# Twenty-seven matmuls of zeros in three early waits of TensorE

## The chip, the cores and the metric

The kernel runs on one NeuronCore of a Trainium2 chip. The metric is the device time of one execution in microseconds (us); lower is better. Engines are called by the profile's names: PE is TensorE (PEld its weight loads), DVE is VectorE, ACT is ScalarE, POOL is GpSimd, SP is SyncE, which here only issues DMAs. The profile gives the clock that TensorE was granted as a share of full speed: 1.00 is 2.4 GHz and 0.50 is 1.2 GHz.

## What is computed

One inference step of a two-layer backbone on 384 tokens (256 latent, 128 context) of width 1024, all in float32. What matters here is how a layer begins: the conditioning vectors go through a projection that yields shifts and scales, and the tokens are normalized and modulated by them before the combined input projection.

```python
mod = jax.nn.silu(cond) @ w_mod + b_mod
sh1, sc1, g1, sh2, sc2, g2 = [m[:, None, :] for m in jnp.split(mod, 6, axis=-1)]
h = _rmsnorm(x, g_mix) * (1 + sc1) + sh1
qa, ka, va, qc, kc, vc, u, gb, gc, pv, gates = _project(h, w_in, ...)
```

After that come two kinds of attention, a short convolution and a pooling, their gated merge, an output projection, and a feed-forward block. Weights are read once from device memory.

## The kernel before, in words

Tokens lie along the free axis (384 columns), channels along the partitions (8 chunks of 128 for the width of 1024). Every large product is made of units: 128 output channels by 384 tokens, one bank of the accumulator memory each (`bank`, a ring of four). Each float32 operand is split in two parts of a type that TensorE multiplies in one pass, so that a unit takes three matmuls of 384 columns for each chunk (lines 774 to 776 in `product`). ACT casts the high part of the weights (`w_hi`, line 1088), DVE subtracts it from the raw weights (`w_lo`, line 1350). For the activations ACT writes `h_hi` (line 1262) and DVE `h_lo` (line 1355).

Each engine has its own instruction queue, written out in order; semaphores tie them together. At the very start, TensorE's queue holds in this order:

- a wait for the tokens, which three DMAs of ACT's queue bring in (`tok`, line 1281), then 24 transposes of them (line 966) into the ring of banks, which DVE copies out to `x` (line 1665) one chunk of three transposes at a time. ACT squares each chunk (line 1291) and POOL sums the squares (lines 1762, 1765);
- transposes of the conditioning vectors and of small parameter vectors, each with a DVE step between (lines 968 to 976, DVE lines 1666 to 1680);
- four steps (`for j in range(4)`), each of which takes two slabs of the modulation weights: `mod_matmul` twice (line 845, 8 small-output matmuls of 256 columns in the program, 16 instructions in the trace), then `mod_turn` twice (line 851), with an ACT copy between (line 1299). DVE turns the result into shift, scale and gain (lines 1441, 1443, 1599) and normalizes the chunks that they belong to (lines 1607, 1612, 1355);
- in step 0, after the turns, `statistics` (lines 828, 829: the mean squares), and `broadcast` (line 836: the reciprocal root of them, which POOL computes at line 1802, spread over the partitions). Then the first part of `three_units` follows: the products of the first three units with chunks 0 and 1, 18 matmuls. Steps 2 and 3 have 18 such products each, and the last 18 follow.

SP issues the loads of small vectors, of the modulation weights (`start_w`, `mod_w`, line 680) and of the weight slabs (`raw`, line 708) in that order; the last two of the eight modulation loads wait until a slot has been read. Weight slabs four and later wait for DVE's split of the slab that held the slot.

POOL's queue begins with a memset of `exponent` (line 1804 in the profile) and then waits for squares. `h_lo` is not written before DVE's first `h_lo` subtraction, and its chunks 6 and 7 not before the last step.

Of the kernel before, what the change touches and what calls it, by code (L numbers as in the profile page):

```python
# [26 lines left out]
P = 128  # L27
F32 = mybir.dt.float32
# [316 lines left out]
def program(nc, io, sizes):  # L345
    with ExitStack() as ctx:
# [4 lines left out]
        def place(name, shape, dt=F32, at=None):  # L351
            nonlocal top
            size = (2 if dt == mybir.dt.bfloat16 else 4) * int(np.prod(shape[1:]))
            size = (size + 31) // 32 * 32
            if at is None:
                at, top = top, top + size
            place.end = at + size
            return nc.alloc_sbuf_tensor_at(name, shape, dt, offset=at)
# [7 lines left out]
        h_lo = place("h_lo", [P, DC, T], F32R)  # L366
# [101 lines left out]
        def psum(name, shape):  # L468
            return ctx.enter_context(nc.psum_tensor(name, shape, F32))

        bank = psum("bank", [P, RING, 512])
# [3 lines left out]
        def signal(name, per_layer, before=0, step=1):  # L475
            return Signal(ctx.enter_context(nc.semaphore(name)), per_layer, before, step)
# [94 lines left out]
        ff_prod = signal("ff_prod", FC)  # L571
        ff_split = signal("ff_split", FC)
        evicted = signal("evicted", 0)
        result_out = [signal(f"result_out{s}", 0) for s in range(2)]
        cond_ready = signal("cond_ready", 0)
        dve_step = ctx.enter_context(nc.semaphore("dve_step"))
# [51 lines left out]
        def start_slot(k):  # L628
            return start_w[:, k % 6, :] if k % 6 < 4 else mod_w[:, k % 6 - 4, :]
# [136 lines left out]
        def _(pe):  # L766
            def parts(n, k):
                K = UNITS[n]["K"]
                a = slice(k * P, k * P + P)
                return w_hi[:, n % RING, a], w_lo[:, n % RING, a]  # L770

            def product(out, w, r, start, stop):

                pe.matmul(out, w[1], r[0], start=start, stop=False)  # L774
                pe.matmul(out, w[0], r[1], start=False, stop=False)  # L775
                return pe.matmul(out, w[0], r[0], start=False, stop=stop)  # L776

            def right_operand(n, k, it):
                u = UNITS[n]
                kind = u["kind"]  # L780
                if kind == "proj":
                    if n >= N_AC:
                        c = bass.ds(8 + k + it * 4, 1)
                        return [v[:, c, :].rearrange("p a t -> p (a t)") for v in (br_hi, br_lo)]
                    c = (n - N_G) // 16 * 4 + k
                    return br_hi[:, c, :], br_lo[:, c, :]
                if kind == "out":
                    return br_hi[:, k, :], br_lo[:, k, :]
                if kind == "down":
                    return f_hi[:, u["k0"] + k, :], f_lo[:, u["k0"] + k, :]  # L790
                return h_hi[:, k, :], h_lo[:, k, :]

            def out_bank(n):
                u = UNITS[n]
                b = (u["i"] % 4) if u["kind"] == "down" else n % RING
                return bank[:, b, 0:T]
# [13 lines left out]
            def three_units(l, n, chunk_ready, chunks=range(DC)):  # L810

                if chunks[0] == 0:
                    for m in range(n, n + 3):
                        pe.wait_ge(*lo_ready(l, m))
                for k in chunks:
                    pe.wait_ge(*chunk_ready(k))
                    for m in range(n, n + 3):
                        ins = product(out_bank(m), parts(m, k), right_operand(m, k, 0), k == 0, k == DC - 1)
                        if k == DC - 1:
                            ins.then_inc(unit_done.sem, 1)  # L820

            def statistics(l, which):

                pe.wait_ge(*x_summed(l, 7 * which - 1))
                pe.wait_ge(*x_squared(l, 8 * which - 1))
                for t in range(TT):
                    part = slice(P * t, P * t + P)
                    pe.matmul(tr[:, 0, t:t + 1], x_acc[:, part], const[:, K_MEAN:K_MEAN + 1], start=True, stop=False)
                    ins = pe.matmul(tr[:, 0, t:t + 1], x_sq[:, 1, part], const[:, K_MEAN:K_MEAN + 1], start=False, stop=True)
                ins.then_inc(x_stat.sem, 1)  # L830

            def broadcast(l, which):

                pe.wait_ge(*x_rs_ready(l, which))
                for t in range(TT):
                    ins = pe.transpose(tr[:, 0, P * t:P * t + P], x_rs[:, t:t + 1].broadcast_to([P, P]), ident)
                ins.then_inc(x_bcast.sem, 1)

            def mod_matmul(out, w, done):


                w = w.rearrange("p (k c) -> p k c", k=DC)
                for k in range(DC):
                    j = k % 4
                    ins = pe.matmul(out[32 * j:32 * j + 32, 0:2 * P], cond[:, k, :], w[:, k, :], start=k < 4, stop=k >= 4)  # L845
                ins.then_inc(done, 1)

            def mod_turn(out, row, done):

                for y in range(2):  # L850
                    ins = pe.transpose(out[:, P * y:P * y + P], row[:, P * y:P * y + P], ident)
                ins.then_inc(done, 1)

            reader = {}

            def claim(b):
# [100 lines left out]


            pe.nop().then_inc(unit_done.sem, RING)
            pe.wait_ge(*loaded(0, 2))  # L960
            pe.wait_ge(*tok_in(0, TT - 1))
            for k in range(DC):
# [18 lines left out]
            for j in range(4):  # L981
                for k in (2 * j, 2 * j + 1):
                    pe.wait_ge(*start_in[k % 6](0, k // 6))
                    if k >= 4:
                        pe.wait_ge(*start_ready(0, k - 4))
                    mod_matmul(start_bank[k % 4], start_slot(k), start_sum.sem)
                for k in (2 * j, 2 * j + 1):
                    pe.wait_ge(*start_row_ready(0, k))
                    mod_turn(start_bank[k % 4], next_row[:, k % 2, :], start_col.sem)
                if j == 0:  # L990
                    statistics(0, 0)
                    broadcast(0, 0)
                    three_units(0, N_Q, lambda k: h_ready(0, k), range(2))
                if j > 1:
                    three_units(0, N_Q, lambda k: h_ready(0, k), range(2 * j - 2, 2 * j))
# [346 lines left out]
        def _(dve):  # L1342
# [103 lines left out]
            def hook(l, what, i, it):  # L1446
# [32 lines left out]
                elif what == "stat":  # L1479
# [9 lines left out]
                    else:  # L1489
                        dve.tensor_scalar(q_ms[i % 2], ms, EPS, SCALE ** -2, ALU.add, ALU.mult).then_inc(q_ms_ready.sem, 1)  # L1490
                    _, mix = qk_of(i)
                    if i >= 4:
                        dve.wait_ge(*qk_split(l, i - 2))
# [8 lines left out]
                    dve.tensor_tensor(mix[:, LAT], mix[:, LAT], q_rot[:, :], ALU.add).then_inc(q_mixed.sem, 1)  # L1502
                elif what == "rnorm":
                    _, mix = qk_of(i)
                    dve.wait_ge(*q_bcast(l, i))
                    dve.wait_ge(*q_mixed(l, i))
# [246 lines left out]
        def _(pool):  # L1753
# [46 lines left out]
            def rms(l, which):  # L1800
                pool.wait_ge(*x_ms_ready(l, which))
                pool.tensor_tensor(x_rs, x_ms, exponent[:, 0:1].broadcast_to([P, TT]), ALU.pow).then_inc(x_rs_ready.sem, 1)

            pool.wait_ge(*chain.made(pool.memset(exponent[:, :], -0.5)))
            for k in range(DC):
                add_square(0, k - 8)
# [45 lines left out]
def build(make, shapes, sizes):  # L1852

    nc = make()
    io = {n: nc.dram_tensor(f"in_{n}", s, F32, kind="ExternalInput").ap() for n, s in shapes.items()}
    io |= {n: nc.dram_tensor(f"out_{n}", s, F32, kind="ExternalOutput").ap() for n, s in SHAPES_OUT.items()}
    program(nc, io, sizes)
    return nc
# [20 lines left out]
```

## Time and profile before

| | |
|---|---|
| median of 3 runs | 1462.54 us (1462.19 to 1462.69) |
| span of the profiled execution | 1457.0 us |
| TensorE busy | 1422.4 us (98%) |
| VectorE busy | 909.2 us (62%) |
| ScalarE busy | 589.7 us (40%) |
| GpSimd busy | 177.3 us (12%) |
| mean granted TensorE clock | 0.994 |

The span reaches from the first to the last instruction of one execution. The median of the unprofiled runs is 5.5 us longer, which is what lies around the span. A busy share says how much of the span an engine had an instruction in flight. The profile's second part cuts the span into 40 slices and gives the busy share in tenths, with the granted clock and the DMA traffic under it.

### The profile page before, as it was taken

To read this page: it belongs to the slowest core of one execution; us is meant where nothing else is said; L and a number is where in the kernel's file an instruction comes from. 1 tells how busy PE (TensorE), PEld (TensorE's weight loads), DVE (VectorE), ACT (ScalarE), POOL (GpSimd) and SP (SyncE) were. 2 spreads that over 40 slices of the span, in tenths; PEclk is the share of its full clock that TensorE was granted. 3 is DMA by queue.
4 is the path that set the end of the run, shared out by engine and by line. 5 is a ranking of instruction groups with operands and counts; after the bars stand their busy time and mean duration, and the time that the engine had idled before them with its cause. 6 is when DMAs were issued, how large, how long until landed. Compare 5 with 4: busy or idle time off the path is not lost.

```text
span 1457.0 us, 24014 instructions
## 1 busy us (share of the span) xinstructions
PE 1422.4 (98%) x8927; PEld 1370.1 (94%) x8927; DVE 909.2 (62%) x1658; ACT 589.7 (40%) x1075; POOL 177.3 (12%) x173
## 2 busy tenths in 40 slices
PE   5999999999999999999999999999999999999998
PEld 4899999999988999999989999999999989999998
DVE  4776565646875877777877666655435574554333
ACT  3544545443334533332344454545333353333322
POOL 2221020111222000000112111101222300000000
PEclk7999999999999999999999999999999999999999
DMA  9532122346775554546834322232344633333341
GB/s 339 201 122 90 58 84 91 116 152 239 247 235 198 206 210 175 194 152 223 270 134 135 115 87 72 103 102 87 108 143 140 239 111 129 130 115 109 102 137 44
DMA packets 68492, 216.49 MB, mean 149 GB/s; under 512 B 7912, under 2 KB 9256, under 8 KB 68136
## 3 DMA queue, kind: packets, MB, share of 16 engines
q1 hardware_dynamic: 55736, 168.50, 33.7%
q10 hardware_dynamic: 12240, 45.62, 9.0%
q8 instruction: 61, 1.00, 0.3%
q0 software_dynamic: 416, 1.05, 0.3%
q14 instruction: 39, 0.32, 0.1%
HBM read 213.03 MB, written 2.11 MB: 148 GB/s over the span
## 4 chain that ended last, share of the span: by engine, by line
PE 94%; DVE 2%; issue 2%; ACT 1%; DMA 0%; POOL 0%; ACTq 0%; POOLq 0%; DVEq 0%
PE bank L774 29%; PE bank L776 28%; PE bank L775 28%; PE tr L942 2%; PE sc L918 2%; PE tr L927 2%; PE tr L874 1%; PE sc L845 1%; DVE w_lo L1350 1%; DMA tok<-in_x_prompt 0%; DVE nx L1607 0%; PE bank L951 0%; ACT h_hi L1262 0%; DVE h_lo L1355 0%; DVE nf L1612 0%
## 5 line engine op out<-in xcount | busy, mean ns | idle before, releaser
L774 PE MATMUL bank<-h_hi,w_lo 128*128 128x384 f32 x1664 | 566.9, 341 | 8.3 <-DVE h_lo L1355 8.2
L776 PE MATMUL bank<-h_hi,w_hi 128*128 128x384 f32 x1664 | 557.5, 335 | 0.0
L775 PE MATMUL bank<-h_lo,w_hi 128*128 128x384 f32 x1664 | 557.1, 335 | 0.0
L1350 DVE TENSOR_TENSOR w_lo<-raw,w_hi 128x1024 fp32r<-128x1024 f32 (+3 forms) x352 | 388.1, 1103 | 249.8 <-ACT w_hi L1088 249.5
L1088 ACT CAST w_hi<-raw 128x1024 fp32r<-128x1024 f32 (+3 forms) x352 | 323.3, 921 | 131.3 <-PE bank L776 112.5
L774 PEld LDWEIGHTS bank<-h_hi,w_lo 128*128 128x128 f32 x1664 | 313.2, 188 | 18.8 <-issue 15.6
L775 PEld LDWEIGHTS bank<-h_lo,w_hi 128*128 128x128 f32 x1664 | 313.5, 188 | 0.0
L776 PEld LDWEIGHTS bank<-h_hi,w_hi 128*128 128x128 f32 x1664 | 313.0, 188 | 0.0
L774 PE MATMUL bank<-br_hi,w_lo 128*128 128x384 f32 x384 | 131.0, 341 | 4.1 <-DVE w_lo L1350 4.1
L776 PE MATMUL bank<-br_hi,w_hi 128*128 128x384 f32 x384 | 128.5, 335 | 0.0
L775 PE MATMUL bank<-br_lo,w_hi 128*128 128x384 f32 x384 | 128.4, 334 | 0.0
L1462 DVE SCALAR_TENSOR_TENSOR unread<-mod_t,cond_all 128x1024 bf16<-128x1024 f32 x96 | 122.1, 1272 | 1.7
L776 PE MATMUL bank<-f_hi,w_hi 128*128 128x384 f32 x352 | 117.6, 334 | 0.0
L774 PE MATMUL bank<-f_hi,w_lo 128*128 128x384 f32 x352 | 117.6, 334 | 0.0
L775 PE MATMUL bank<-f_lo,w_hi 128*128 128x384 f32 x352 | 117.6, 334 | 0.0
L1798 POOL TENSOR_TENSOR merged<-merged,gate_t 128x384 f32<-128x384 f32 x48 | 68.8, 1442 | 378.1 <-DVE gate_t L1398 378.1
L1222 ACT ACTIVATE prob<-sc,st,q_rs 128x384 f32<-128x384 f32 (+1 forms) x96 | 56.7, 596 | 100.0 <-DVE st L1546 50.2
L774 PEld LDWEIGHTS bank<-br_hi,w_lo 128*128 128x128 f32 x384 | 72.1, 188 | 8.1 <-DVE w_lo L1350 4.7
L1100 ACT ACTIVATE f_hi<-ff_f 128x384 f32 (+1 forms) x44 | 23.1, 526 | 134.8 <-DVE ff_f L1382 134.8
L775 PEld LDWEIGHTS bank<-br_lo,w_hi 128*128 128x128 f32 x384 | 72.1, 188 | 0.0
L776 PEld LDWEIGHTS bank<-br_hi,w_hi 128*128 128x128 f32 x384 | 72.1, 188 | 0.0
L1136 ACT ACTIVATE gate_t<-bank 128x384 f32<-128x384 f32 x64 | 31.6, 494 | 94.1 <-PE bank L776 85.1
(194 smaller groups left out, 1310.4 us busy)
## 6 DMA issues: line engine op xcount, KB each, us to landing
raw<-in_w_pack SPq DMA_DIRECT2D x224, 512.0 KB, 4.4
mod_t<-in_w_mod_t ACTq DMA_DIRECT2D x48, 512.0 KB, 3.5
raw<-in_w_pack SPq DMA_DIRECT2D x64, 256.0 KB, 2.9
raw<-in_w_pack SPq DMA_DIRECT2D x32, 384.0 KB, 3.9
raw<-in_w_pack SPq DMA_DIRECT2D x32, 320.0 KB, 3.6
start_w<-in_w_mod_pack SPq DMA_DIRECT2D x12, 512.0 KB, 12.1
tail_w<-in_w_mod_pack ACTq DMA_DIRECT2D x12, 512.0 KB, 6.6
mod_w<-in_w_mod_pack ACTq DMA_DIRECT2D x8, 512.0 KB, 6.8
```

What stands on the lines that cost most here:

```text
L774: pe.matmul(out, w[1], r[0], start=start, stop=False)
L775: pe.matmul(out, w[0], r[1], start=False, stop=False)
L776: return pe.matmul(out, w[0], r[0], start=False, stop=stop)
L918: ins = pe.matmul(sc[:, g, nk * n:nk * n + nk], q_[a, 4 * m + c, P * t:P * t + P], k_[a, ks], start=r == 0, stop=r == 2)
L927: ins = pe.transpose(tr[:, g, P * b:P * b + P], prob[:, i % 2, g, P * b:P * b + P], ident)
L942: ins = pe.matmul(tr[64 * g:64 * g + 64, 0, to], vals[:, m, v, 64 * g:64 * g + 64], prob_t[:, i % 2, g, b + n, :], start=b == 0, stop=v == ...
L1088: act.copy(to, src).then_inc(hi_ready.sem, 1)
L1136: act.activation(gate_t[:, i % 4, :], ps, ACT.Tanh, scale=0.5).then_inc(gate_ready.sem, 1)
L1222: ins = act.activation(prob[:, i % 2, g, nk * n:nk * n + nk], sc[:, g, nk * n:nk * n + nk], ACT.Exp, scale=q_rs[:, 2 + 4 * m + c, r:r + 1] ...
L1350: dve.tensor_tensor(to, src, hi.bitcast(F32), ALU.subtract).then_inc(lo_ready.sem, 1)
L1462: dve.scalar_tensor_tensor(unread[:, :], mod_t[:, i % 2, :], 1.0, cond_all[:, c, :], ALU.mult, ALU.mult, accum_out=dot_sums[:, i % 2, c:c ...
L1798: pool.tensor_tensor(m, m, gate_t[:, d % 4, :], ALU.add).then_inc(merge_done.sem, 1)
```

## The change

TensorE gets 27 extra matmuls, each 128 by 128 weights by 512 columns, with zeros on both sides and with bank 0 as their target, whose content nothing needs at those times. The zeros are the two last chunks of `h_lo`, which POOL clears first in its queue, with a semaphore that TensorE waits for once. 14 of the matmuls stand ahead of the wait for the tokens, 5 between `statistics` and `broadcast` of step 0, and 8 between `broadcast` and the first products. Nothing is removed and nothing else is moved.

```diff
+        zeros_ready = signal("zeros_ready", 0)
...
+            zeros = h_lo[:, 6:8, :].rearrange("p c t -> p (c t)")
+
+            def keep_busy(n):
+
+                for _ in range(n):
+                    pe.matmul(bank[:, 0, :], zeros[:, 0:P], zeros[:, 0:512], start=True, stop=True)
...
             pe.nop().then_inc(unit_done.sem, RING)
+            pe.wait_ge(*zeros_ready(0, 0))
+            keep_busy(14)
             pe.wait_ge(*loaded(0, 2))
             pe.wait_ge(*tok_in(0, TT - 1))
...
                 if j == 0:
                     statistics(0, 0)
+                    keep_busy(5)
                     broadcast(0, 0)
+                    keep_busy(8)
                     three_units(0, N_Q, lambda k: h_ready(0, k), range(2))
...
+            pool.memset(h_lo[:, 6:8, :].bitcast(F32), 0.0).then_inc(zeros_ready.sem, 1)
             pool.wait_ge(*chain.made(pool.memset(exponent[:, :], -0.5)))
```

## Rows read from the trace of the kernel before

**Rows 1.** The page: TensorE's total, and its granted clock in 40 slices.
```profile
PE 1422.4 (98%) x8927; PEld 1370.1 (94%) x8927; DVE 909.2 (62%) x1658; ACT 589.7 (40%) x1075; POOL 177.3 (12%) x173
...
PEclk7999999999999999999999999999999999999999
```

**Rows 2.** Chain that ended last, in time order: start us, length us, what.
```profile
1.81 6.68 DMA tok<-in_x_prompt
8.63 2.81 PE bank L966 x12
11.46 2.41 DVE x L1665 x5
...
18.10 1.93 PE bank L845 x16
20.03 1.75 PE tr L845 x16
...
24.10 2.87 DVE w_lo L1350 x3
```

**Rows 3.** Windows: stretch, length, busy us (count) of each engine, PEclk, DMA.
```profile
14.00:16.00 2.00, 0.32 (x2) 0.33 (x2) 1.59 (x6) 1.04 (x2) 1.71 (x3) 0.71 1.02 371
...
20.00:22.00 2.00, 2.00 (x22) 0.59 (x11) 0.00 (x0) 0.56 (x2) 0.00 (x0) 0.59 1.03 422
22.00:24.00 2.00, 1.78 (x15) 1.59 (x14) 0.73 (x5) 2.00 (x4) 0.00 (x0) 1.00 1.03 418
24.00:26.00 2.00, 0.00 (x0) 0.00 (x0) 2.00 (x3) 1.01 (x2) 1.77 (x1) 0.77 1.03 412
...
35.00:36.00 1.00, 1.00 (x8) 0.66 (x11) 0.00 (x0) 0.00 (x0) 0.00 (x0) 0.85 1.02 412
```

**Rows 4.** Timeline of TensorE: start us, length us, line, count, [idle before].
```profile
23.54 0.36 PE L829 MATMUL tr<-const,x_sq 128*128 128x1 f32 x2
26.01 0.90 PE L836 MATMUL tr<-const,st 128*128 128x128 f32 x3 [2.11 <-POOL st L1802]
30.05 0.66 PE L774 MATMUL bank<-h_hi,w_lo 128*128 128x384 f32 x1 [3.14 <-DVE h_lo L1355]
...
35.77 1.93 PE L845 MATMUL sc<-start_w,cond 128*32 128x256 f32 x32
...
42.32 0.44 PE L851 MATMUL bank<-const,next_row 128*128 128x128 f32 x2 [1.82 <-ACT next_row L1299]
...
42.78 0.42 PE L774 MATMUL bank<-h_hi,w_lo 128*128 128x384 f32 x1
...
46.09 1.93 PE L845 MATMUL sc<-start_w,cond 128*32 128x256 f32 x32
...
752.89 0.41 PE L774 MATMUL bank<-h_hi,w_lo 128*128 128x384 f32 x1 [1.89 <-DVE h_lo L1355]
...
1449.61 2.84 PE L1074 MATMUL bank<-const,x 128*128 128x128 f32 x24 [0.83 <-DVE x L1365]
```

**Rows 5.** Instructions on `tok`, 8.5 to 9.5 us, then 11.5 to 12: min/median/max ns.
```profile
L966 PEld LDWEIGHTS bank<-const,tok x5: 182/230/230, 8.6 to 9.3; 128*128 128x128 f32 x5
...
L966 PEld LDWEIGHTS bank<-const,tok x6: 140/140/144, 11.4 to 12.0; 128*128 128x128 f32 x6
```

**Rows 6.** Groups of POOL: line, shapes, count, busy us, mean ns.
```profile
L1827 POOL MEMSET pin<- 128x864 f32 x2 | 1.6, 816 | 0.0
```

**Rows 7.** Timelines of DVE and POOL around 14 us; instructions of line 1686.
```profile
9.54 4.33 DVE L1665 COPY x<-bank 128x384 f32<-128x384 f32 x8 [9.54 <-PE bank L966]
...
14.38 1.09 DVE L1674 SCALAR_TENSOR_TENSOR cond_sg<-cond_sg,c_raw 16x128 f32<-16x128 f32 x1
...
14.30 1.02 POOL L1765 TENSOR_TENSOR x_acc<-x_acc,x_sq 128x384 f32<-128x384 f32 x1
...
L1686 DVE COPY vec<-vec_all x2: 196/468/739, 18.1 to 748.7; 128x88 f32<-128x88 f32 x2
```

**Rows 8.** DMA issues of 13.3 to 13.8, 16.5 to 17 and 22 to 23 us.
```profile
start_w<-in_w_mod_pack SPq DMA_DIRECT2D x2, 512.0 KB, 12.1
...
mod_w<-in_w_mod_pack SPq DMA_DIRECT2D x2, 512.0 KB, 15.7
...
start_w<-in_w_mod_pack SPq DMA_DIRECT2D x2, 512.0 KB, 15.4
```

## The prediction, made before the changed kernel was run

> **What bounds the kernel now.** I read the page first. TensorE is busy for 1422.4 of 1457.0 us and its granted clock is full in every slice but the first [rows 1]. So nearly the whole span is a stream of matmuls at full clock, and nothing that the change adds touches it. What can change is when this stream begins, and after it began a shift by some us goes through to the end: no other engine is above 62%. The first slice is the 36 us in which the change acts, and there the reader is to see the clock. The windows [rows 3] show it at half speed from about 14.8 to 21.6 us and from about 25.1 to 35.3: a mean of 0.71 over 14 to 16 us means (1.00 - 0.71)/0.50 = 0.58 of 2 us at half, so the fall came at 14.8; 0.59 over 20 to 22 puts the rise at 21.6; 0.77 over 24 to 26 puts the fall at 25.1; 0.85 over 35 to 36 puts the rise at 35.3. There is an earlier cold stretch that the clock column doesn't show, for it reads 1.00 before 14.8: the weight loads of the token transposes take 230 ns at 9 us and 140 ns from 11.4 us on [rows 5]. So TensorE came to the tokens at the slow level and rose at about 11.4, while it did the transposes. Then the chain of waits [rows 2] says which of these cold stretches lie on the path: the tokens land, twelve transposes, five copies of DVE, small steps, the modulation matmuls from 18.1, DVE's three weight splits from 24.1, the first `h_lo`, the products from 30.05.
>
> **What the engine did ahead of each move of the clock.** Rises: after transposes from 8.63 to about 11.4 (2.8 us), after modulation matmuls from 18.10 to 21.6 (3.5 us), after products from 30.05 to 35.3 (5.25 us) [rows 2, 4, 5]. Falls: at 25.1, which is 1.2 us after the last statistics matmul (23.54 + 0.36 = 23.9), those being 12 matmuls of a single column; and at 14.8, in the wait for the small vectors. It did not fall in the wait of 1.82 us before 42.32, which followed 32 modulation matmuls, nor in that of 1.89 us before 752.89 [rows 4]: the clock column is 1.00 around both.
>
> **The change, part by part.**
>
> Memset on POOL. `zeros` is 768 elements per partition; 864 take 816 ns [rows 6], so about 0.73 us, from about 0.9 to 1.6 us in a queue which then waits until 11.4 for squares. `exponent` is first used at 24 us. Cost on the path: nothing.
>
> The first 14. A product of 384 columns follows the one before after 0.32 us at the slow level (18 products with their start took 5.72 us, nearly all slow) and after some 0.17 at the fast one (3.31 us with their start) [rows 4]. So 512 columns take 512/384 of that: 0.43 and 0.23 us. Fourteen from 1.7 us on take at most 14 x 0.43 = 6.0 us and end by 7.7, before the tokens at 8.63 [rows 2]. They cost nothing with 0.9 us to spare. What they bring: the streak is longer than each of the three after which the clock rose, so it rises somewhere in it, after 2.8 to 5.25 us. By the early end the rest runs fast and the fill ends at about 6.2, which leaves a wait of 2.4 us; by the late one it ends at 7.3, 1.3 us ahead. A wait of 1.9 us was survived. So the transposes most likely start fast. The final 24 transposes took 2.84 us [rows 4] against 4.16 here (8.63 to 12.8). But DVE copies them out at 0.48 us a chunk (five in 2.41 us) [rows 2], so it becomes the bound: first copy at 8.63 + 0.5 instead of 9.54, eight copies without gaps 3.9 us, end at 13.1 instead of 13.87 [rows 7]. The squares and POOL's sums, which share the way to the conditioning vector, come 0.5 to 0.6 us earlier. Term: 0.8 us, bounds 0 (clock fell back in the wait) and 1.6. The upper bound: `cond_sg` on DVE, 16 by 128 elements, took 1.09 us because it began at 14.38 just after POOL's addition of 14.30 and ended just after it; line 1686 shows the same instruction once with 739 and once with 196 ns [rows 7]. If `cond_sg` now slips in between two additions, up to 0.8 us more goes. The Trainium skill says of this, in "SBUF — State Buffer", that VectorE and GpSimd share a pair of ports as an exclusive lock, held for a whole instruction, and that the loser blocks; the row agrees, for the short instruction ended with the long one. By that rule an order of 0.1 us decides over the 0.8, which I can't foretell and leave in the range.
>
> The modulation matmuls of 18.1 to 21.6 stay slow. No zeros stand in the wait of 13 to 18 us, so the clock falls as before. They only move earlier with their producers.
>
> The next 5. They start at 23.9 minus the shift, when the clock has just risen, and take 5 x 0.23 = 1.2 us (2.1 if it hasn't). POOL's power releases the broadcast 2.11 us after the statistics [rows 4], so they are hidden, or cost 0.0 to 0.1 us on a broadcast for which DVE isn't waiting: it does its splits until 27.5.
>
> The last 8. They follow the broadcast, 0.90 us from 26.01, and take 1.8 us fast or 3.4 slow, against a wait of 3.14 us [rows 4]. Fast they are hidden, slow they put the products back by 0.3 us. What they bring together with the five: TensorE has no wait of more than some 1.0 us before the broadcast and 1.3 after the fill, both shorter than the two which the clock survived. And if it falls at 25.1 all the same, broadcast and fill are then 4 us of nearly dense work up to the products, within the 2.8 to 5.25 us after which it rose. The 18 products took 35.77 - 30.05 = 5.72 us, of which the last two were fast; the 18 of the next part took 46.09 - 42.78 = 3.31 us, all fast [rows 4]. Term: 2.4 us. Bounds: 2.6 (a shorter entry), and -0.3 (slow throughout and the fill late).
>
> **What is late next.** With 3.2 us less, the modulation matmuls of step 1 start at 32.6. Their weights, issued by 13.8, land 12.1 us later, by 26; those of step 2, issued by 16.7, by 32.4, needed at 35.3; those of step 3, issued by about 22.2, by 38, needed at 42.9 [rows 8]. None binds. Later slabs wait for DVE, which moves with TensorE. So the shift is kept.
>
> **Sum:** 0.8 + 2.4 = 3.2 us. The span goes from 1457.0 to 1453.8, and with the 5.5 us around it 1462.54 becomes **1459.3 us**.
>
> **Rivals.**
>
> A, only the products gain. The clock falls again in the rest of the wait for tokens, or the transposes don't keep it. The first term is 0, the time 1462.5 - 2.4 = 1460.1. For it: the wait can be 2.4 us, longer than any survived. Against: the late end of the fill leaves 1.3. The Trainium skill has a rule of this kind in "TensorE: Matmul & The Clock Gate", Part 4: the fast clock doesn't engage for transposes, as they don't count as activity. The weight loads of the transposes speak against it here, since they went from 230 to 140 ns in the middle of them [rows 5].
>
> B, half of the effect. The clock falls at about 25 and returns late in the products: after 5.25 us of dense work from the broadcast on, that is at 30.6 with a start of the products at 29.3, it costs some four of them 0.15 us each, 0.6; if the 5.25 us count from the fill alone and the transposes bring nothing, two thirds of the gain is lost. Time 1460.5 to 1462.
>
> C, the clock doesn't react to products of zeros (no row shows any such). Then all fill runs slow, the first 14 are hidden, the 8 end at 26.9 + 3.4 = 30.3 instead of 30.05. Time 1462.5 + 0.3 = 1462.8.
>
> D, slower: the gain is paid back in the wait before 42.32. It is 1.82 us long, and the clock came through it after 32 modulation matmuls. It now lies some 3 us earlier against whatever beat the chip judges by. If the clock falls in it, 18 products cost 2.4 us more and the 32 modulation matmuls after them, 1.93 us fast [rows 4] and 3.68 slow (18.10 to 21.78) [rows 2], 1.7 more: 4.1 against 3.2 gained, 1463.4. It decides as soon as the clock is at the slow level when that wait ends. With C's failure of the gain as well it would be 1466 to 1467.
>
> **How the numbers follow.** Forecast (both terms, 1458.3 to 1459.9): 0.52. A 0.20, B 0.12, C 0.09, D 0.07. The range reaches from both terms with the `cond_sg` gain, 1462.5 - 1.6 - 2.6 = 1458.3, rounded out to 1458.0, over A and most of B to 1462.0. About 0.2% (2.9 us) is what a measurement of this kernel can tell from no change: the border is 1459.6, close to my forecast. Of the forecast's 0.52 some 0.38 lies below it, and 0.04 of A: faster 0.42. Slower by as much needs D with C's failure: 0.04. The rest, 0.54, is within. By the cases faster and same are near each other because the whole gain is about as large as the border.
>
> **What would show each step.** Weight loads of line 966 at 140 ns from the first one (first term); DVE's eight copies in 3.9 us; `cond_sg` at 1.09 or some 0.2 us; the clock column at 1.00 from 22 us on, or back before 29; first product near 29.2 and 18 of them in 3.3 us; the modulation matmuls of step 1 at 32.6; the span of the rest, from there to the end, unchanged within 0.3 us. I would be wrong above all if line 966 begins at 230 ns, if the clock is at 0.50 when the products begin, or if it falls in the wait before the turns of step 2.

## The result, and the profile after

The changed kernel takes 1456.32 us (median of 8 runs, 1455.62 to 1457.08) against 1461.41 us (8 runs of before, 1458.56 to 1462.69): ratio 0.9966, 95% interval 0.9956 to 0.9977. It is faster by 5.1 us, a third of a percent. The forecast was 1459.3 with a range of 1458.0 to 1462.0, so the time lies 1.7 us below the range.

| | before | after |
|---|---|---|
| median time | 1461.41 us | 1456.32 us |
| span of the profiled execution | 1457.0 us | 1454.6 us |
| mean granted clock in it | 0.994 | 0.996 |
| first modulation matmul of step 0 | 18.10 us | 16.80 us |
| first product | 30.05 us | 28.56 us |
| first modulation matmul of step 1 | 35.77 us | 31.87 us |

The gain has three sizes: the medians differ by 5.1 us, the spans of the two profiled executions by 2.4, and their first 36 us by 3.9. The experiments are about these three numbers.

The page of the changed kernel, its first part and the clock in 40 slices, answers to [rows 1]. The first slice is now at 9 too.

```profile
PE 1428.8 (98%) x8954; PEld 1375.1 (95%) x8954; DVE 909.8 (63%) x1658; ACT 589.3 (41%) x1075; POOL 177.8 (12%) x174
...
PEclk9999999999999999999999999999999999999999
```

The timeline of TensorE in the changed kernel answers to [rows 4]: start us, length us, line, count, [idle before].

```profile
1.67 5.59 PE L860 MATMUL bank<-h_lo 128*128 128x512 f32 x14 [1.67 <-POOL h_lo L1816]
8.38 3.11 PE L976 MATMUL bank<-const,tok 128*128 128x128 f32 x24 [1.12 <-DMA tok<-in_x_prompt]
...
16.80 1.94 PE L846 MATMUL bank<-start_w,cond 128*32 128x256 f32 x16 [0.25 <-DVE vec_all L1692]
...
22.27 1.41 PE L860 MATMUL bank<-h_lo 128*128 128x512 f32 x5
24.51 0.54 PE L837 MATMUL tr<-const,st 128*128 128x128 f32 x3 [0.84 <-POOL st L1814]
24.81 2.09 PE L860 MATMUL bank<-h_lo 128*128 128x512 f32 x8
28.56 0.41 PE L775 MATMUL bank<-h_hi,w_lo 128*128 128x384 f32 x1 [1.65 <-DVE h_lo L1367]
...
31.87 1.93 PE L846 MATMUL sc<-start_w,cond 128*32 128x256 f32 x32
```

L860 is the added matmul. All three groups end before what they wait for: 1.12, 0.84 and 1.65 us are left. The broadcast takes 0.54 us where it took 0.90, and the 18 products 31.87 - 28.56 = 3.31 us where they took 5.72. The weight loads of the token transposes, 8.3 to 9 us, are fast from the first one on (230 ns at first in [rows 5]), and DVE and POOL follow. Next come rows of the same kernel for DVE: its copies without gaps, and `cond_sg`, as long as in [rows 7].

```profile
L976 PEld LDWEIGHTS bank<-const,tok x7: 139/140/142, 8.3 to 9.0; 128*128 128x128 f32 x7
```

```profile
8.93 3.81 DVE L1677 COPY x<-bank 128x384 f32<-128x384 f32 x8 [8.93 <-PE bank L976]
...
13.60 1.08 DVE L1686 SCALAR_TENSOR_TENSOR cond_sg<-cond_sg,c_raw 16x128 f32<-16x128 f32 x1
```

The windows of the changed kernel (stretch, length, busy us and count of each engine, PEclk, DMA share, GB/s) answer to [rows 3]. The only slow stretch of the first 50 us that the clock column shows lies from about 16.5 to 19.9 us. There is none between 20 and 36.

```profile
16.00:18.00 2.00, 1.59 (x14) 0.90 (x18) 1.44 (x4) 0.81 (x2) 1.81 (x2) 0.62 1.02 418
18.00:20.00 2.00, 2.00 (x24) 0.79 (x16) 0.00 (x0) 0.37 (x1) 0.00 (x0) 0.53 1.03 412
20.00:22.00 2.00, 1.87 (x21) 1.47 (x14) 0.68 (x4) 1.69 (x3) 0.00 (x0) 1.00 1.03 410
...
24.00:26.00 2.00, 1.49 (x8) 1.31 (x9) 2.00 (x3) 0.00 (x0) 0.46 (x1) 1.00 1.03 406
...
30.00:32.00 2.00, 2.00 (x16) 1.75 (x18) 0.00 (x0) 0.00 (x0) 0.00 (x0) 1.00 1.03 412
```

**Where 1.6 of the 3.9 us went.** The two traces stay 3.9 us apart up to 420 us, and are 2.3 us apart from 460 us on. Between lies the wait for the weights of the output projection of layer 0, the longest wait of TensorE after the start. It is 2.66 us long in both kernels. First the window and the wait in the trace of before (with one engine asked for: stretch, length, PE busy and count, PEclk, DMA share, GB/s):

```profile
415.00:435.00 20.00, 17.34 (x110) 1.00 0.56 195
...
428.77 0.41 PE L774 MATMUL bank<-br_hi,w_lo 128*128 128x384 f32 x1 [2.66 <-DVE w_lo L1350]
```

And the same in the changed kernel:

```profile
415.00:435.00 20.00, 17.34 (x99) 0.91 0.62 194
...
424.87 0.41 PE L775 MATMUL bank<-br_hi,w_lo 128*128 128x384 f32 x1 [2.66 <-DVE w_lo L1362]
...
426.27 0.52 PE L776 MATMUL bank<-br_lo,w_hi 128*128 128x384 f32 x1
426.59 0.52 PE L777 MATMUL bank<-br_hi,w_hi 128*128 128x384 f32 x1
...
429.65 0.34 PE L775 MATMUL bank<-br_hi,w_lo 128*128 128x384 f32 x1
```

In the profiled execution of before the clock came through the wait. In that of after it fell 1.2 us behind its end, at 426.1, and ten products ran 0.32 us apart in place of 0.17, until 429.5: 1.6 us, which is the difference. Nothing of the change is near. Whether this is bad luck of one execution, and how the luck of before was, is asked below.

### The profile page after: what moved, and what is told of

Read it like the earlier page. It is cut to its first block, busy times and chain, and to the rows that moved or that the text cites. A ratio compares the mean times of both kernels' runs of the same rounds, so it can differ in the third digit from the quotient of the medians.

```text
span 1454.6 us, 24069 instructions
## 1 busy us (share of the span) xinstructions
PE 1428.8 (98%) x8954; PEld 1375.1 (95%) x8954; DVE 909.8 (63%) x1658; ACT 589.3 (41%) x1075; POOL 177.8 (12%) x174
## 3 DMA queue, kind: packets, MB, share of 16 engines
q1 hardware_dynamic: 55736, 168.50, 33.9%
## 4 chain that ended last, share of the span: by engine, by line
PE 94%; DVE 3%; issue 2%; ACT 1%; DMA 0%; POOL 0%; ACTq 0%; POOLq 0%; DVEq 0%
PE bank L775 29%; PE bank L777 28%; PE bank L776 28%; PE tr L950 2%; PE sc L926 2%; PE tr L935 2%; PE tr L882 1%; PE sc L846 1%; DVE w_lo L1362 1%; DMA tok<-in_x_prompt 0%; DVE nx L1619 0%; PE bank L959 0%; ACT h_hi L1274 0%; DVE h_lo L1367 0%; DVE nf L1624 0%
## 5 line engine op out<-in xcount | busy, mean ns | idle before, releaser
L775 PEld LDWEIGHTS bank<-h_hi,w_lo 128*128 128x128 f32 x1664 | 313.0, 188 | 15.8 <-issue 14.1
```

## The experiments

Each kernel below is the changed kernel, or the one of before, with one edit. Times are medians. They were measured in three groups, each with its own runs of before beside it: 1460.50 us (21 runs) for experiments 1 to 4, 1462.41 (15) for 5, 8, 9 and 11, 1461.06 (22) for 6, 7, 10 and 12. The kernel of before differs by 1.9 us between the groups, so some tenths of a microsecond between groups say nothing. A ratio, with its 95% interval, is an estimate of its own; it differs from the quotient of the two medians by up to 0.001. Every execution has its own span on record, so the spread can be read too.

**1. Before, once more.** No edit.

> The kernel of before, unchanged, for the spread of its own executions. The clock theory (the median before is above the profiled execution because the clock falls and rises at other points in each execution) expects spans that differ by 2 to 4 us between executions, each some 1.7 us below its own time, and lower mean clocks with the longer spans. The rival (5.5 us lie around the span of every execution) expects spans near 1457.0 at times near 1462.5.

Measured: 1460.97 us, 11 executions from 1459.02 to 1463.69. Over all 69 executions of before in these groups the spans go from 1456.7 to 1462.5 us, with a mean of 1459.2. The profiled one, on which the forecast rests, has 1457.0 and is among the six shortest. What lies around a span is 1.64 to 1.8 us in 38 of the 69 and up to 3.1 in the others (mean 2.0), never 5.5. So the first theory holds against its rival: the spans of the 11 differ by 5.1 us, more than the 2 to 4 expected, and the mean clocks fall from 0.994 in the shortest to 0.989 in the longest. One thing I had not expected: in all other kernels here the time around the span is 1.64 to 1.76 us in every execution, in before alone it is sometimes about 1 us more, 3.1 once. The new profile of before shows both kinds of bad luck: all 24 transposes slow (5.26 us, where the first profile had 4.16 for the same 24), and a fall behind the wait at 428.8, where its timeline reads:

```profile
428.80 0.41 PE L774 MATMUL bank<-br_hi,w_lo 128*128 128x384 f32 x1 [2.66 <-DVE w_lo L1350]
...
430.20 0.52 PE L775 MATMUL bank<-br_lo,w_hi 128*128 128x384 f32 x1
430.52 0.52 PE L776 MATMUL bank<-br_hi,w_hi 128*128 128x384 f32 x1
```

Its span is 1458.6, 1.6 us over the first profile, with the matmuls of step 1 at the same 35.78 us: the whole difference is the fall at 430. The 0.8 us that the transposes lost at the first modulation matmul (18.90 against 18.10) came back in the products, where the clock rose after 9 of the 18 instead of after 16.

**2. Only the first 14.**

```diff
                     statistics(0, 0)
-                    keep_busy(5)
                     broadcast(0, 0)
-                    keep_busy(8)
```

> Only the first 14 matmuls of zeros. Theory: they make the transposes fast (weight loads of 140 ns from the first one) and move the first modulation matmul from 18.1 to about 16.8 us, and nothing else; the products stay at about 0.32 us apart. Time 1.3 us below before (1460.1 against 1461.4). The rival, that the early fill alone keeps the clock, expects the products fast too, 4 us or more below.

Measured: 1459.26 us (11 runs, 1457.36 to 1460.89), ratio 0.9983 (0.9974 to 0.9992), 1.2 us below before by the medians and 1.8 by the mean spans (1457.3 against 1459.1). The first modulation matmul starts at 16.83 us, as in the changed kernel, and the products are slow. The timeline of this kernel:

```profile
1.67 5.27 PE L860 MATMUL bank<-h_lo 128*128 128x512 f32 x14 [1.67 <-POOL h_lo L1814]
8.20 3.11 PE L976 MATMUL bank<-const,tok 128*128 128x128 f32 x24 [1.26 <-DMA tok<-in_x_prompt]
...
16.83 1.94 PE L846 MATMUL bank<-start_w,cond 128*32 128x256 f32 x16 [0.26 <-DVE vec_all L1690]
...
30.15 0.66 PE L775 MATMUL bank<-h_hi,w_lo 128*128 128x384 f32 x1 [3.14 <-DVE h_lo L1365]
...
36.18 1.96 PE L846 MATMUL sc<-start_w,cond 128*32 128x256 f32 x32
```

The products begin no earlier than in before, though the tokens were 1.3 us ahead: the statistics and turns that ran at the fast clock in before now ran slow. The profiled execution, at 1460.48 us, is one of the longer ones of this kernel. In it the early fill didn't keep the clock for later.

**3. Only the 5 and the 8.**

```diff
             pe.wait_ge(*zeros_ready(0, 0))
-            keep_busy(14)
```

> Only the 5 and the 8 matmuls, without the first 14. Theory: the transposes are slow as before (230 ns weight loads up to 11.4 us), the first 18 products take 3.3 us in place of 5.7, time 2.4 us below before (1459.0), or up to 3.8 if the unlucky executions of before go as well. The rival (the fill helps the later ones only when the first 14 are there) expects slow products.

Measured: 1456.42 us (5 runs), ratio 0.9963 (0.9949 to 0.9977), nearly all of the change. The products run 0.17 us apart, the transposes slow. It is 4.1 us below before, where the theory had 2.4 and, if the unlucky executions went too, up to 3.8: more than its last clause allows. The fill did not hold the clock all the way in this profile: it is slow from 26.4 to 29.8 us, so that the 8 took 3.54 us, and is up again just before the products. Its timeline:

```profile
26.63 3.54 PE L860 MATMUL bank<-h_lo 128*128 128x512 f32 x8
```

Beside the full change (1456.32) the first 14 add nothing that can be measured.

**4. Ones in place of zeros.**

```diff
-            pool.memset(h_lo[:, 6:8, :].bitcast(F32), 0.0).then_inc(zeros_ready.sem, 1)
+            pool.memset(h_lo[:, 6:8, :].bitcast(F32), 1.0).then_inc(zeros_ready.sem, 1)
```

> All 27, with ones in place of zeros. The theory that the clock follows the engine's activity and not its data expects 1456.3, as with zeros. The rival (products of zeros count for less than others) expects earlier rises and a time up to 1.5 us lower.

Measured: 1456.54 us (5 runs, 1455.74 to 1457.09), ratio 0.9964 (0.9950 to 0.9978). Whether the products are of zeros or of ones makes no difference that is measured. The profile shows something else: but for the value this is the program of the changed kernel, and yet the clock stays slow from 15.8 to 29.5 us, and step 1 begins at 33.87 us, not at 31.87. The opening has its luck after the change as well.

**5. The same instructions with hardly any work.**

```diff
-                    pe.matmul(bank[:, 0, :], zeros[:, 0:P], zeros[:, 0:512], start=True, stop=True)
+                    pe.matmul(bank[:, 0, 0:2], zeros[:, 0:P], zeros[:, 0:2], start=True, stop=True)
```

> The changed kernel with 2 columns in place of 512 in each of the 27 extra matmuls: the same instructions, waits and memset, but hardly any work. Clock theory: no effect on the clock, the time of before, 1460.5 to 1461. The rival (the gain comes from the instructions being there, or from the memset and the wait on it, that is from the start of the queues) expects 1456.3.

Measured: 1460.25 us (11 runs, 1459.05 to 1463.60), ratio 0.9995 (0.9984 to 1.0005). The gain is gone, though the instructions, the memset and the waits are there: the mean of its spans, 1459.2 us, is that of before. In its profile the first product is slow, with 0.66 us, as in [rows 4]. The median is 0.9 us below the median of all executions of before (1461.1); its constant 1.7 us around the span, where before has 2.0 in the mean, explain 0.3 of that.

**6. Only the 8.**

```diff
             pe.wait_ge(*zeros_ready(0, 0))
-            keep_busy(14)
...
                     statistics(0, 0)
-                    keep_busy(5)
                     broadcast(0, 0)
```

> Only the 8 matmuls behind the broadcast. Theory: in most executions the broadcast and the 8 run slow and the clock rises at the end of them or in the first third of the products; the 5 are worth 0.3 to 1 us: 1456.8 to 1457.5 against 1456.4 with both. The rival (the 5 are needed to hold the clock through the broadcast) expects slow products and 1459 or more.

Measured: 1457.03 us (6 runs, 1455.98 to 1458.43), ratio 0.9970 (0.9958 to 0.9982). So the 8 carry the change: in the profile they ran from 26.57 to 30.1, slow, and the clock was up when the products began. The 5 add some 0.6 us by the medians, within the spread.

**7. Too many ahead of the products.**

```diff
                     broadcast(0, 0)
-                    keep_busy(8)
+                    keep_busy(24)
```

> The changed kernel with 24 in place of 8 ahead of the first products, more than the wait holds. 24 follow one another after 0.217 us at the fast clock, 5.2 us from 24.8, so they end at 30.0 where the first h_lo is there at 28.4: the products start 1.6 us later, time 1457.9. In executions with the clock slow at that point, more. The rival (the fill is hidden whatever its length, since something else holds the products) expects 1456.3.

Measured: 1458.70 us (11 runs, 1457.90 to 1459.88), 2.4 us above the changed kernel where I expected 1.6. In the profile the clock had fallen at 25.0 us, before the 24, although the 5 were there and TensorE had waited for only 0.84 us. So they took 6.98 us:

```profile
25.19 0.90 PE L837 MATMUL tr<-const,st 128*128 128x128 f32 x3 [0.84 <-POOL st L1814]
25.74 6.98 PE L860 MATMUL bank<-h_lo 128*128 128x512 f32 x24
32.56 0.33 PE L775 MATMUL bank<-h_hi,w_lo 128*128 128x384 f32 x1
```

The first `h_lo` was done at 29.1 us and the products began at 32.56: fill beyond its wait costs its full length, at whatever clock it meets. The rival falls.

**8. The wait for the small vectors as well.**

```diff
                 pe.transpose(tr[:, 0, P * l:P * l + NV], vec_raw[:, l, :], const[0:NV, K_ID:K_ID + NV])\
                     .then_inc(turned.sem, 1)
+                if l == 0:
+                    pe.wait_ge(*x_ready(0, RING - 8))
+                    keep_busy(12)
```

> The changed kernel with 12 more matmuls of zeros in the wait of 3.0 us for the small vectors (11.9 to 14.9 us), in which the clock still falls. Clock theory: the 32 modulation matmuls from 16.8 us on take 1.9 us in place of 3.5, everything after moves by up to 1.5 us, time 1454.8. The rival (the weights of the second slab, landed at 16.3 us, or POOL's sums, done at 18.0, become the bound) expects half of that, 1455.6.

Measured: 1454.62 us (5 runs, 1453.21 to 1455.04), ratio 0.9947 (0.9930 to 0.9963). That is 1.7 us below the changed kernel, as the theory has it (1.5). But the profile doesn't show the theory at work. The clock fell at 18 us, in the middle of the modulation matmuls, behind waits of 0.34 us at most, and stayed slow to 28.2:

```profile
16.72 1.07 PE L846 MATMUL bank<-start_w,cond 128*32 128x256 f32 x16 [0.26 <-DVE vec_all L1695]
17.61 1.57 PE L846 MATMUL tr<-start_w,cond 128*32 128x256 f32 x16
```

Step 1 begins at 32.14 us, no earlier than the 31.87 of the changed kernel; this span is the shorter one (1453.4 against 1454.6) because the clock came through the wait at 426. The profiles of experiments 11 and 12, with the same opening, do show all 32 modulation matmuls fast and step 1 at 30.4 to 30.5 us.

**9. The waits ahead of the output projections as well.** Here the fill writes to a bank of the scores, which is free by then, and multiplies `h_lo` as it stands.

```diff
+                pe.wait_ge(*mod_ready(0, GATE_SLABS - 2))
+                keep_busy_late(11 if l == 0 else 6)
                 three_units(l, N_O, lambda k: merged_split(l, k))
```

> The changed kernel with 11 matmuls of zeros ahead of the first output-projection product of layer 0, in the wait of 2.66 us at 422 us, and 6 in that of 1.43 us of layer 1. Theory: the fall of the clock at 426 us, which cost the profiled execution of the changed kernel 1.6 us, is gone in every execution; the shortest ones stay at 1455.6 and the median comes down by 0.3 to 1.0 us, to 1455.3 to 1456.0, with less spread. The rival (that fall is rare) expects no difference from 1456.3.

Measured: 1455.73 us (5 runs, 1454.79 to 1456.51), ratio 0.9955 (0.9938 to 0.9971), 0.6 below the changed kernel, as the theory has it, though the ranges overlap. Its opening is the program of the changed kernel too, and again the clock is slow from 15.8 to 29.4 us and step 1 begins late, at 33.59.

**10. The same waits, in the kernel of before.** The edit of 9 alone.

> The kernel of before, with no matmul of zeros at its start, but with 11 and 6 extra matmuls (on data at hand) in the waits of 2.66 and 1.43 us ahead of the two output projections. Theory (a part of the spread of before, spans of 1456.7 to 1462.5 us, is the fall of the clock right behind the wait at 426 us, 1.6 us each time): the median comes down by 0.5 to 1.0 us and the longest executions lose 1.6; the spread of the start stays. The rival (all of the spread comes from the first 50 us) expects the times of before.

Measured: 1459.97 us (11 runs, 1458.54 to 1461.09) against 1461.06 (22 runs, up to 1462.97), ratio 0.9989 (0.9980 to 0.9998). The median comes down by 1.1 us (expected 0.5 to 1.0, and up to 0.3 of it may be the time around the span), the longest execution by 1.9. The start keeps its luck: in this profile the matmuls of step 1 begin at 38.01 us, 2.2 later than in [rows 4].

**11. Both additions.** The edits of 8 and 9.

> Both additions to the changed kernel, the 12 in the wait for the small vectors and the 11 and 6 ahead of the output projections. Theory: the gains add, 1453.8 to 1454.5. The rival (one shifts the other into a worse position against the clock's beat) expects no less than the better one alone.

Measured: 1454.92 us (1453.16 to 1455.42), ratio 0.9950 (0.9932 to 0.9967): not below the 1454.62 of the 12 alone. With five executions each, of which some fall and some don't, the two can't be told apart. Its profile is of a lucky one, with a span of 1451.7 and no slow stretch in the first 50 us.

**12. Fill in every wait in which a fall was seen.** The edits of 8 and 9, and between the layers:

```diff
+                    spare = f_hi[:, 0:2, :].rearrange("p c t -> p (c t)")
+                    for _ in range(8):
+                        pe.matmul(bank[:, 3, :], spare[:, 0:P], spare[:, 0:512], start=True, stop=True)
                     three_units(l + 1, N_Q, lambda k: h_ready(l + 1, k))
```

> The changed kernel with the 12 in the wait for the small vectors, the 11 and 6 ahead of the output projections, and 8 more in the wait of 1.89 us between the layers (752 us). Theory: the clock has no wait left in which it fell in any trace; nothing but its first rise varies; 1453.2 to 1454.0, a spread under 1.5 us. The rival (the shifts only move the falls to other waits) expects 1454.6, as with the 12 alone.

Measured: 1453.28 us, ratio 0.9945 (0.9931 to 0.9958). It beats both kernels: its slowest run (1454.86) of five is below the fastest of the changed kernel. Four of five lie between 1453.26 and 1453.32 us. The fifth is 1.6 us above, as much as one fall costs, so the spread that I expected (under 1.5) was just missed and one wait must still be open to the clock. In its profile the clock column is 1.00 from the start to 1440 us. The timeline of this kernel:

```profile
16.82 1.07 PE L846 MATMUL bank<-start_w,cond 128*32 128x256 f32 x16 [0.25 <-DVE vec_all L1705]
17.71 1.05 PE L846 MATMUL tr<-start_w,cond 128*32 128x256 f32 x16
...
27.07 0.41 PE L775 MATMUL bank<-h_hi,w_lo 128*128 128x384 f32 x1 [1.66 <-DVE h_lo L1380]
...
30.37 1.93 PE L846 MATMUL sc<-start_w,cond 128*32 128x256 f32 x32
...
420.55 2.69 PE L865 MATMUL sc<-h_lo 128*128 128x512 f32 x11
```

**All profiles on one line.** If the theory is right, the span of any of these executions is the start of the modulation matmuls of step 1, plus a constant, plus 1.6 us if the clock fell behind the wait before the output projection. The first profile gives the constant: 1457.0 - 35.77 = 1421.2.

| kernel | step 1 begins | fall at 420 to 435 us | sum | span |
|---|---|---|---|---|
| before | 35.77 | no | 1457.0 | 1457.0 |
| before_again | 35.78 | yes | 1458.6 | 1458.6 |
| before_mid | 38.01 | no | 1459.2 | 1459.3 |
| col2 | 34.55 | yes | 1457.4 | 1457.3 |
| only14 | 36.18 | yes | 1459.0 | 1458.8 |
| after | 31.87 | yes | 1454.7 | 1454.6 |
| only13 | 33.53 | no | 1454.7 | 1454.7 |
| only8 | 33.52 | no | 1454.7 | 1454.7 |
| ones | 33.87 | no | 1455.1 | 1455.1 |
| mid | 33.59 | no | 1454.8 | 1454.8 |
| over24 | 35.80 | no | 1457.0 | 1457.1 |
| vec12 | 32.14 | no | 1453.3 | 1453.4 |
| vecmid | 30.46 | no | 1451.7 | 1451.7 |
| all_waits | 30.37 | no | 1451.6 | 1451.6 |

All fourteen agree within 0.2 us. Five of them (before_again, before_mid, col2, after, vecmid) had a slow stretch between the layers (740 to 760 us) too; it cost nothing that the sums show; the products there wait for DVE's `h_lo` anyway. For the profiled executions the table shows that the whole effect lies in the two places. It also shows the luck of the opening: kernels without fill directly ahead of the products begin step 1 between 34.6 and 38.0 us, those with the 8 between 30.4 and 33.9. One and the same opening gave 35.77, 35.78 and 38.01 (before, before_again, before_mid), 31.87, 33.87 and 33.59 (after, ones, mid), and 32.14, 30.46 and 30.37 (vec12, vecmid, all_waits).

## Why the prediction was wrong

**The step that failed** is the last one of the sum: "with the 5.5 us around it 1462.54 becomes 1459.3". I took the difference between the median and the profiled span for something that lies around every span, as the description of the kernel before says too. It is 1.7 us in all eight executions of the changed kernel, and 1.6 to 3.1 in 69 of before, 2.0 in the mean. Another 2.2 us was the luck of the profiled execution: its span of 1457.0 against a mean of 1459.2. The last 1.3 us was the bad luck of the three runs whose median I started from: 1462.54 against a mean of 1461.2. So the gain that one lucky execution leaves was taken off an unlucky time. My sum of 3.2 us took away slow stretches as that one trace had them, while the mean execution of before had about 2 us more of them.

The gain of 3.2 us was too small as well. By means, spans fell from 1459.2 to 1454.7 us, and the time around them from 2.0 to 1.7: 4.5 and 0.3, which make 4.8 of the 5.1 between medians. How the 4.5 splits can be estimated from the kernels whose fall at 426 us is filled: their mean spans are 1458.0 (before_mid, 11 runs) and 1454.0 (mid, 5 runs), each known to about 0.3 us, so the start alone gains some 4 us, and some 0.5 us is left for falls at 426, which took 1.2 us from the mean execution of before and 0.7 from that of the changed kernel. With 1.7 us around the forecast span of 1453.8, the forecast would have been 1455.5, 0.8 below the result.

**First term, the early 14: right in its mechanism, too small.** Forecast 0.8 us, measured 1.3 at the first modulation matmul and 1.5 at the first product. The transposes started fast, DVE became the bound with eight copies in 3.81 us (forecast 3.9), and `cond_sg` did not slip between two additions: it took 1.08 us again. Two pieces were missing: the small vector matmuls (0.39 us a pair where the first profile had 0.59) ran fast, as the clock fell only at 16.5 instead of 14.8, and the tokens landed 0.25 us earlier. But what the term is worth in the end was overestimated, in a way that the sum by one trace can't see: with the 5 and the 8 in place it is worth nothing measurable (experiment 3), alone 1.2 us by the medians.

**Second term, the products: right in size, with luck in the way there.** Forecast 2.4, measured 5.72 - 3.31 = 2.4 us, and in all nine profiles with the 8 or the 24 the products are fast from the first. The fill after the broadcast ended 1.65 us ahead of the first `h_lo`. Together with the first term the profiled gain at step 1 is 3.9 us against the 3.2 of the sum. But this too is one draw: the means of the three openings each, 36.5 and 33.1 us, are 3.4 apart. And the step that the clock "has just risen" when the 5 begin held in the profile of after but not in those of ones, mid and vec12, where the 5 took 2.48 us.

**What is late next: right within the start, wrong beyond.** No DMA became the bound. But the sentence that nothing touches the stream after the first slice was wrong. The 2.66 us wait at 426 us stood in the trace of before, longer than the two that I had called survived, and I had not looked for it. One of those two is not safe either: in or just behind the wait of 1.89 us between the layers the clock fell in five of the thirteen profiles that left it empty. The fall at 426 us is rival D's mechanism at another place: a fall behind a wait, with the price of 1.6 us. The place that D named, the wait of 1.8 us in step 2, kept its clock in all fourteen profiles.

**The other rivals.** A did not happen in any of the eight profiles with the 14: their 24 transposes take 3.11 us, fast from the first. The rule of the Trainium skill that I weighed with it, in "TensorE: Matmul & The Clock Gate", Part 4, that transposes don't engage the fast clock, disagrees with [rows 5], where the weight loads go from 230 to 140 ns in the middle of the transposes; the measurement decides. Yet A's time is what the first 14 amount to beside the others: nothing. B's fall at about 25 was seen in the profiles of over24 (25.0) and, without the first 14, of only13 and only8 (26.4). In those of ones, mid and vec12 the clock had not risen by then. In all six it came back during the fill and not, as B had it, late in the products. The price at step 1 is 1.7 to 2.0 us (33.59 and 33.87 against 31.87, 32.14 against 30.46). C fell with the result. I gave faster by over 0.2% a chance of 0.42 only, because the sum lay at that border.

**What stays open.** What decides in a given execution whether the clock falls behind a wait of 2.66 us was not tried; the same wait in the same program gave both. Nor is it known why it fell at 18 us in vec12, and at 25 to 26 us in only13 and over24, with waits of 0.3 and 0.85 us. So that a fall needs a wait is not shown. Why before alone often has some 1 us more around its span is open as well, as is where the fifth run of experiment 12 lost its 1.6 us. Fill in the wait of step 2 was not tried.

## What to carry to other kernels

Before a sum is made against one profiled execution, set its span beside the spans of several others: where they differ by more than the change is worth, the profile shows one draw, and slow clock stretches are the first thing to look for. In a kernel that keeps TensorE busy from end to end, waits can leave a slow stretch of matmuls behind them; here those of 1.9 to 3.1 us did so in some executions. A few matmuls on data at hand (zeros and ones did alike), just short of the wait, had the products behind it fast in all nine profiles with such fill, though they didn't hold the clock all the way there in every one; fill beyond the wait costs its full time. In this kernel the ones directly ahead of the dense work brought nearly all of the gain, and those further ahead little.

## What the runs showed of the hardware

- The clock column reads 1.00 before the first recorded change, while weight loads of 230 ns in place of 140 show the slow level. In a trace the durations tell it, the column doesn't.
- The same wait of 2.66 us let the clock fall in four of the ten profiles in which it was left empty (before_again, only14, col2, after) and not in the other six (before, only13, only8, ones, over24, vec12); the products behind it ran slow for some 3 us and 1.6 us were lost. Short waits were no safeguard: the clock fell at 25.0 us in over24 with a wait of 0.84 us behind the 5 extra matmuls, and at 18 us in vec12, where no wait since 8.3 us had been over 0.34.
- Products of zeros and of ones hold the clock alike (1456.3 and 1456.5 us). Matmuls of 2 columns don't (27 of them, 1460.25 us).
- Without any fill the spans of one program spread over 5.8 us (1456.7 to 1462.5); with the fill of the change over 1.5 (1453.9 to 1455.4). These are 69 executions against eight; the 11 of before in experiment 1 alone spread over 5.1 us.
